# Convolutional FFN: the order of one add and one subtraction on VectorE

### Which function is being tuned?

```python
def conv_ffn(h, prev, w_up, w_dw, b_dw, w_down):      # D_MODEL 1024, D_FF 2816
    up = h @ w_up
    g, u = jnp.split(up, 2, axis=-1)
    gc, st = causal_dwconv(g, prev, w_dw)             # width 3, along the tokens
    a = jax.nn.silu(gc + b_dw) * u
    return a @ w_down, st

# in trunk, for each layer:
#   x = x + y                    (y of the token mixer)
#   h = rmsnorm(x, norm_ffn[i])
#   y, st = conv_ffn(h, ...)
#   x = x + y
```

### What does the change do?

The add of a group's first down tile to x moves ahead of the subtraction that writes the low half of the group's second chunk. The operations themselves, their number and the order on all other engines are the same. The last down tiles of each layer, behind the loop, are not touched.

```diff
-            def ffn_chunk(m, par, chunk, layer, k, trip, slot):
+            def ffn_chunk(m, par, chunk, layer, k, trip, slot, between=None):
...
                 V.tensor_tensor(yy, yy, result(s), ALU.mult).then_inc(taken[s], 1)
+                if between is not None:
+                    between()
                 dve.wait_ge(a_high, m - (KC - 1))
                 V.tensor_tensor(a_lo[:, slot, par, :], y[par][:, :], a_hi[:, slot, par, :].bitcast(f32),
                                 ALU.subtract).then_inc(a_ready, 1)
...
-                def up(m, chunk, k0, trip, slot):
+                def up(m, chunk, k0, trip, slot, between=None):
                     for p in range(2):
-                        ffn_chunk(m + p, p, chunk + p, layer, k0 + 2 * p, trip, slot)
+                        ffn_chunk(m + p, p, chunk + p, layer, k0 + 2 * p, trip, slot, between if p else None)
 
                 def down(k0, trip):
-                    for f in range(KC):
+                    for f in range(1, KC):
                         add_x(f, name, k0 + f, trip)
...
-                        up(i * 4 + (m0 + 2 + 2 * n), i * 4 + (2 + 2 * n), k0, i, (n + 1) % 2)
+                        up(i * 4 + (m0 + 2 + 2 * n), i * 4 + (2 + 2 * n), k0, i, (n + 1) % 2,
+                           lambda: add_x(0, name, k0 + 4, i))
                         down(k0 + 4, i)
```

### What did one profiled run look like?

How to read it: one execution, slowest core, us unless ns; L and a number is a source line. 1 busy time by engine, 2 the same in 40 slices (tenths; PEclk the granted TensorE clock), 3 DMA queues, 4 the chain that set the end, 5 groups by cost and what they waited for, 6 DMA issues and landing times.

```text
span 2738.3 us, 40374 instructions
## 1 busy us (share of the span) xinstructions
PE 2612.5 (95%) x16774; PEld 2474.4 (90%) x16774; DVE 1450.5 (53%) x1328; ACT 508.7 (19%) x905; POOL 715.5 (26%) x405
## 2 busy tenths in 40 slices
PE   6999999999999999988999999789999999999995
PEld 6999999999999999977888888559899999999995
DVE  6333436444444444466777777633654444444446
ACT  3000112000000000124444444420200000000012
POOL 3333323322233332321111111002323222333332
PEclk9999999999999999999999999999999999999997
DMA  3111111111111111131111111631111111111111
GB/s 128 47 47 47 41 46 46 41 46 47 47 47 47 40 46 39 50 110 39 40 40 40 40 47 40 206 120 47 39 39 47 47 47 47 47 47 47 47 42 63
DMA packets 58213, 149.00 MB, mean 54 GB/s; under 512 B 5458, under 2 KB 25682, under 8 KB 58066
## 3 DMA queue, kind: packets, MB, share of 16 engines
q1 hardware_dynamic: 49186, 122.42, 13.8%
q10 hardware_dynamic: 8880, 24.29, 2.3%
HBM read 128.91 MB, written 17.78 MB: 54 GB/s over the span
## 4 chain that ended last, share of the span: by engine, by line
PE 88%; DVE 7%; issue 2%; ACT 2%; DMA 1%; SPq 0%; DVEq 0%; ACTq 0%
PE bank L442 26%; PE bank L446 26%; PE bank L445 25%; PE bank L615 3%; PE bank L555 3%; PE bank L588 2%; DVE h_lo L1062 1%; DVE x L1160 1%; DVE y L1150 1%; ACT a_hi L744 1%; DVE total L1072 1%; DVE h_lo L1108 1%; PE bank L453 1%; PE bank L558 0%; PE bank L678 0%
## 5 line engine op out<-in xcount | busy, mean ns | idle before, releaser
L442 PE MATMUL bank<-h_hi,w_hi 128*128 128x352 f32 x3648 | 1195.5, 328 | 40.2 <-DVE h_lo L1062 21.7
L446 PE MATMUL bank<-h_hi,w_lo 128*128 128x352 f32 x3648 | 1179.4, 323 | 0.0
L445 PE MATMUL bank<-h_lo,w_hi 128*128 128x352 f32 x3648 | 1175.5, 322 | 0.0
L442 PEld LDWEIGHTS bank<-h_hi,w_hi 128*128 128x128 f32 x3648 | 688.1, 189 | 56.6 <-issue 36.6
L416 POOL CAST w_hi<-raw 128x1024 fp32r<-128x1024 f32 x196 | 212.5, 1084 | 1960.9 <-PE bank L442 1914.1
L445 PEld LDWEIGHTS bank<-h_lo,w_hi 128*128 128x128 f32 x3648 | 692.7, 190 | 0.0
L446 PEld LDWEIGHTS bank<-h_hi,w_lo 128*128 128x128 f32 x3648 | 688.7, 189 | 0.0
L418 POOL TENSOR_TENSOR w_lo<-raw,w_hi 128x1024 fp32r<-128x1024 f32 x196 | 493.2, 2517 | 15.7
L1160 DVE TENSOR_TENSOR x<-x,bank 128x1056 f32<-128x1056 f32 x192 | 238.8, 1251 | 319.1 <-PE bank L446 319.1
L442 PE MATMUL bank<-a_hi,w_hi 128*128 128x352 f32 x1056 | 343.4, 325 | 8.5 <-DVE x L1160 8.5
L445 PE MATMUL bank<-a_lo,w_hi 128*128 128x352 f32 x1056 | 341.5, 323 | 0.0
(11 more groups left out here) (104 smaller groups left out, 1654.3 us busy)
## 6 DMA issues: line engine op xcount, KB each, us to landing
raw<-weights SPq DMA_DIRECT2D x196, 512.0 KB, 3.4
page_k<-cache_k SPq DMA_DIRECT2D x16, 512.0 KB, 7.0
page_v<-cache_v SPq DMA_DIRECT2D x16, 512.0 KB, 6.3
x_spill<-x ACTq DMA_DIRECT2D x8, 528.0 KB, 6.4
k_out<-k_t ACTq DMA_DIRECT2D x8, 528.0 KB, 2.7
v_out<-v_t ACTq DMA_DIRECT2D x8, 528.0 KB, 2.7
x<-x_spill ACTq DMA_DIRECT2D x8, 528.0 KB, 7.4
y_out<-y_rows ACTq DMA_DIRECT2D x3, 1408.0 KB, 5.2
```

Source lines behind the costliest of these rows:

```text
L442: mm = nc.tensor.matmul(o, w_hi[w][:, c0:c0 + P], hi, start=first, stop=False)
L445: nc.tensor.matmul(o, w_hi[w][:, c0:c0 + P], lo, start=False, stop=False)
L446: return nc.tensor.matmul(o, w_lo[w][:, c0:c0 + P], hi, start=False, stop=last)
```

### What were the times without the change?

| | before |
|---|---|
| median of 3 runs | 2736.73 us (2732.05 to 2737.2) |
| profiled execution, its own time | 2740.34 us |
| its span | 2738.3 us |
| TensorE matmul (PE) busy | 2612.5 us, 95% |
| TensorE weight load (PEld) busy | 2474.4 us, 90% |
| VectorE (DVE) busy | 1450.5 us, 53% |
| GpSimd (POOL) busy | 715.5 us, 26% |
| ScalarE (ACT) busy | 508.7 us, 19% |
| granted TensorE clock, mean | 0.983 of full speed |
| add to x on VectorE, 192 of them | 238.8 us, 1251 ns each |
| `a_lo` subtraction on VectorE, 44 of them | 106.8 us, 2428 ns each |

### What was expected?

TensorE was taken to bound the kernel, its matmuls busy 95% of the span. Removing a 0.70 us loss in each of twenty groups gives 14 us, hence 2722.7 us, range 2717 to 2729.

### Did it help?

New time over old: 0.9974, so close to no change.

| | before | after |
|---|---|---|
| median, 8 runs each on one chip | 2736.66 us (2731.91 to 2737.72) | 2727.77 us (2725.7 to 2735.21) |
| ratio | | 0.9974, 95% interval 0.9964 to 0.9985 |
| profiled execution, its own time | 2740.34 us | 2725.7 us |
| span of the profiled execution | 2738.3 us | 2723.7 us |
| granted TensorE clock, mean | 0.983 | 0.982 |

What follows compares the result with a forecast made beforehand.

Steps and rivals of the forecast that it cites:

- the stall: FFN loops, between second and third down tile: TensorE waits for VectorE's add to x, 0.70 us a group, and this vanishes.
- 1.21 us for an add: VectorE's two adds to x after the subtraction: each taken as 1.21 us, the first then running from 860.2 to 861.4.
- the wait should vanish and nothing replaces it: Third and fourth down tiles: both adds finish before TensorE needs them, so the whole 0.70 us a group is saved.
- the 14 us as the whole sum: Both FFN loops: twenty groups at 0.70 us each give 14 us, all on the path that sets the end.
- faster by over 0.2%: Whole kernel: the outcome given chance 0.89, beside 0.09 for within 0.2% and 0.02 for slower.
- The rival to a slower kernel: Moved subtraction stretched by another 2.52 us, stalling the fourth tile 2.0 us, 1.3 us a group lost, 2763 us; slower 0.02.

Runs made afterwards that it cites:

- the second old-order trace: New order in the second layer's loop alone, the first layer keeping the order of before; 2730.94 us beside 2737.16 for the kernel before, ratio 0.9976.
- A second comparison: The changed kernel run once more, unaltered, against the kernel before on one chip; 2725.92 us beside 2735.08, ratio 0.9967.

### Why the prediction missed part of the way

**The direction and the stall were right.** The prediction said that TensorE stood still once in each of the twenty groups (a group is four up tiles and eight down tiles), because VectorE did a subtraction before the add that empties the PSUM buffer for the third down tile, and that this wait would vanish. The trace after has none of the twenty. In the profiled pair the down tiles of the two loops fell from 479.2 us to 464.2, 0.75 us a group. The prediction had 0.70, read correctly from the starts of two matmuls and not from the list of waits, where the loss stood as 8.5 us in all; it left out that in eleven of the twenty groups the later down tiles, behind the stall, were also paced more slowly, 2.90 us each where they take 2.88 now. With the stall put back in one layer alone, that layer's down tiles took 239.5 us and the other's 232.1. Its 1.21 us for an add is half of a row that merges two adds; each takes 1.25 us and the second begins before the first has ended, which changes nothing in the forecast.

**The step that failed is "the wait should vanish and nothing replaces it", and with it the 14 us as the whole sum.** It took 0.16 us from one matmul to the next as a constant. It isn't one. In these traces the up tiles run at three steady paces at the same granted clock of 1.00: 72 matmuls, one up tile, take 11.44, 11.52 or 11.60 us, and the four up tiles of a group keep the pace with which they begin. Before the change, in every second group, the ones whose up tiles have no loop branch just ahead of them, six of ten sets of up tiles took 45.77 us and four 46.40. With the stall gone all of them take 46.40, ten of ten in each of two traces. That gave back 3.8 us (230.1 to 232.0 us in each loop). The ups of the other groups, which begin behind a short break, scatter by some tenths of a us each and moved by 0.3 us up in one trace and 0.6 us down in the other.

**The fast up tiles had come with the stall.** With the old order, in the ten second groups of the kernel before and in five of a kernel that had the new order in its second layer alone, the pace of the up tiles followed that of the down tiles just ahead of them without exception. Where the later down tiles, behind the stall, took 2.90 us each (all eight together about 23.85 us), the up tiles took 45.77 us, in eight groups; where they took 2.88 (together about 23.73 us), the up tiles took 46.40, in seven. Without the stall the down tiles take 2.88 us each, 23.04 together, and the up tiles 46.40, in all 25 second groups of three traces. So what comes back depends on how many groups were fast before: in the five groups of the second old-order trace only two were, and its second groups stand 1.3 us a layer under the new order's, not 1.9.

**The main cause of the measured outcome:** the stalls' 15.0 us went, and 4.1 us came back in slower up tiles, so the loops became 10.9 us shorter in the profiled pair; a second trace of the changed kernel had them 11.9 us shorter than before, with 3.1 us given back. An extra matmul of 16 columns ahead of the up tiles of every second group, nothing else changed, took these from 46.40 to 45.88 us with its own cost in it, and the kernel from 2725.92 to 2720.17 us. The same extra matmul with the old order gave 2740.31 us, and loops 16.4 us longer than with the new order, 15.8 of it in the down tiles. So removing the stall is worth the whole forecast where the pace is not lost, and the pace moves with the instructions of the other engines unchanged.

**The size.** The prediction was 2722.7 us with 2717 to 2729 as range, and the median was 2727.77 us: at the upper end of the range, with 8.9 us gained instead of 14. The ratio of 0.9974 on the median before would be 2729.5 us, just past it. The chance of 0.89 stood on faster by over 0.2%; the ratio says 0.26%, but its interval (0.9964 to 0.9985) reaches down to 0.15%, so that case is likely and not certain. The loops' 10.9 us lie just outside that interval, which ends at 9.9 us. A second comparison gave 9.2 us by the medians, with an interval of 5.5 to 12.6 us (0.9954 to 0.9980), which holds both 10.9 and 11.9. Some 2 to 4 us between the loops and the measured gain are thus not located. The stages outside the loops are not the same in every execution (454.3 to 460.8 us ahead of the first loop, 819 to 825 us between the loops, over seven traces), more than the difference in question.

**The rival to a slower kernel** was that the subtraction would be stretched in its new place, by another 2.52 us. The opposite came: it took 1.25 us there, in all twenty groups. That costs or gives nothing that the trace shows, because TensorE no longer waits for VectorE's adds.

**What stays open:** by what in TensorE a stretch's begin decides its pace. The runs show which widths of an extra matmul moved it (16 to 208 and 304 columns to the fast pace, 256 to the middle one, 352 not at all; all but the 16 columns in one group each), and that it follows the pace of the tiles ahead. Why the old order with the extra matmul was 5.2 us slower than the kernel before by the medians, though its traced loops were 0.5 us shorter, is open too.

### What carries over to other kernels?

When an engine reads a buffer that blocks the bottleneck, the operation that empties it goes ahead of those whose result is wanted later; here that removed a stall of 0.7 us in each of twenty places. Where a stall is removed from a saturated TensorE, the matmuls behind it may come to run at another pace, so compare the length of equal stretches of matmuls from start to start, not only the waits. One pair of profiles can flatter: the spans of the profiled executions before and after differed by 14.6 us, close to the forecast, and 6.2 us of it lay in front of the changed code.

### What did the runs show of the hardware?

In the up tiles equal matmuls of 352 columns followed each other at 158.9, 160.0 or 161.1 ns (11.44, 11.52 and 11.60 us for 72) at a granted clock of 1.00, its level of 2.4 GHz. The difference of 1.4% held for stretches of 46 us. The Trainium skill, "TensorE: Matmul & The Clock Gate", section "Wait — 56ns, not 53.3ns?", has the start-to-start distance of back-to-back matmuls at the full clock as the columns over 2.4 GHz and about 2.5 ns; an estimate by that for 352 columns is 149.2 ns. In this stream, where a weight load stands ahead of each matmul, the measured distance is 10 to 12 ns longer and not one number, and the measurement decides.

VectorE's subtraction of the second chunk's low half took 2.52 us in its old place and 1.25 us in the new one. In one group of the kernel before it began at 859.74, while GpSimd was at its own subtraction for the next weights (timeline of GpSimd, kernel before):

```profile
858.74 2.40 POOL L418 TENSOR_TENSOR w_lo<-raw,w_hi 128x1024 fp32r<-128x1024 f32 x1
```

That one ended at 861.14, and VectorE's at 862.26, 1.1 us behind it. In the same group after the change GpSimd's (timeline, kernel after) ended at 852.07, and VectorE's began at 852.29, when it was over:

```profile
849.66 2.41 POOL L418 TENSOR_TENSOR w_lo<-raw,w_hi 128x1024 fp32r<-128x1024 f32 x1
```

The summaries of all 44 subtractions, minimum, median and maximum in ns, tell the same; before:

```profile
L1152 DVE TENSOR_TENSOR a_lo<-y,a_hi x44: 1258/2457/2529, 442.7 to 2659.0; 128x1056 fp32r<-128x1056 f32 x44
```

and after:

```profile
L1154 DVE TENSOR_TENSOR a_lo<-y,a_hi x44: 1251/1850/2464, 436.6 to 2646.9; 128x1056 fp32r<-128x1056 f32 x44
```

In both traces every one of the subtractions that overlapped one of GpSimd's (42 before, 22 after) took 2.44 to 2.53 us and ended 1.11 or 1.12 us behind it; every other took 1.25 or 1.26 us. The add to x, which has one input in PSUM, took 1.25 us while GpSimd's subtraction ran (851.12 to 852.37). The Trainium skill, "SBUF — State Buffer", section "SBUF: two separate sides", says that GpSimd and VectorE operations with two SBUF inputs share a pair of ports as an exclusive lock, so that the later one blocks for the whole instruction. These rows agree with it: twice the time when the two overlap, 1.25 us when they don't.
